# Values and forget gate of the second attention projected token-major ahead of its units

## The edit

The six value projections and the gate are taken out of the sequence and computed in two groups ahead of the units, with the input as stationary operand and the weights as moving one, so that the result is token-major: 384 value columns in the first group, 384 value columns and the 12 gate columns in the second. Each group uses four banks, one for each 128 tokens. The evictions multiply by a factor per token, from a column sum of squares; `vtb`, the transposes and the two-slot `vnb` go, and all values stay in `vnb`. The gate is turned by four transposes. The 14 remaining projections have a new order (`B_IN`), the second memory unit stands one place later in `UNITS`, and `FILL` hands each unit one or two projections. Some tiles move: `qr`, `c3`, `pb`, `ptb`.

```diff
-          ("gate", 1, 1), ("b_qm", 2, 2), ("b_pair", 18, 18), ("b_out", 8, 8), ("b_f1", 44, 44),
+          ("b_v", 6, 0), ("b_in", 14, 14), ("b_out", 8, 8), ("b_f1", 44, 44),
...
+BSETS = ((0, 3), (3, 3), (6, 2))
+NG = 12
+B_IN = [("m", 0), ("k", 0), ("q", 0), ("k", 1), ("q", 1), ("k", 2), ("q", 2), ("m", 1),
+        ("k", 3), ("q", 3), ("k", 4), ("q", 4), ("k", 5), ("q", 5)]
...
-        vnb = at("vnb", [P, 2, TT, P], F32, 64)
-        vtb = at("vtb", [P, S], F32, 68)
+        vnb = at("vnb", [P, TT, TOKW], F32, 64)
+        gl = at("gl", [P, TT, NG], F32, 8)
...
+        bbank = [zb, [*po, ob, st]]
...
-        UNITS = [("mb", 0), ("fx", 0), ("fx", 1), ("mb", 1), ("fx", 2), ("fx", 3), ("fx", 4), ("fx", 5)]
-        FILL = [3, 3, 2, 2, 2, 3, 3, 0]
+        UNITS = [("mb", 0), ("fx", 0), ("fx", 1), ("fx", 2), ("mb", 1), ("fx", 3), ("fx", 4), ("fx", 5)]
+        FILL = [2, 2, 2, 2, 1, 2, 2, 0]
...
ScalarE, ahead of the units
+            value_hi(2)
+            value_hi(3)
+            act.wait_ge(c_sum, 3)
+            nc.scalar.activation(sm[:, 52:56], ob[:, 256:260], ACT.Sqrt, bias=eps, scale=1.0 / D).then_inc(c_root, 1)
+            norm_root(act, 3, rbc[:, :])
+            table(EXP_LN_SET)
+            act.wait_ge(c_rec, 3)
+            for b in range(TT):
+                if b == 0:
+                    act.wait_ge(w_used, C0["b_v"] + 3)
+                nc.scalar.activation(vnb[:, b, :VW], bbank[0][b][:, :VW], ACT.Copy, scale=sm[:, 52 + b:53 + b]).then_inc(b_vn, 1)
+            for i in range(4, 7):
+                value_hi(i)
...
VectorE, ahead of the units
+            value_lo(2)
+            value_lo(3)
+            dve.wait_ge(c_root, 3)
+            nc.vector.reciprocal(sm[:, 52:56], sm[:, 52:56]).then_inc(c_rec, 1)
+            norm_factor(dve, 3, rbc[:, :])
+            for i in range(4, 7):
+                value_lo(i)
+            for b in range(TT):
+                r = sm[:, 52 + b:53 + b]
...
+                nc.vector.tensor_scalar(vnb[:, b, VW:], bbank[1][b][:, :VW], r, None, ALU.mult)
+                nc.vector.tensor_scalar(gl[:, b, :], bbank[1][b][:, VW:VW + NG], r, None, ALU.mult).then_inc(b_vg, 1)
+            value_lo(7)
...
TensorE
-            job(pe, [(c, c, KD)], J0["gate"], J0["gate"], X, XL, ready=(x_lo, X0["kv"]))
-            norm_sum(pe, X0["kv"] + 8, 3)
...
+            def kv_values(g, mid):
+                for i, (k0, nk) in enumerate(BSETS):
+                    n, w = C0["b_v"] + 3 * g + i, VW + NG * g
+                    s = n % 2
+                    pe.wait_ge(w_lo, n + 1)
+                    for k in range(k0, k0 + nk):
+                        if g == 0:
+                            pe.wait_ge(x_lo, X0["kv"] + k + 1)
+                        if k == KD - 1:
+                            mid()
+                        a, b = wh[:, s, (k - k0) * w:(k - k0 + 1) * w], wl[:, s, (k - k0) * w:(k - k0 + 1) * w]
+                        for m in range(TT):
+                            hi, lo = xh[:, k, m * P:(m + 1) * P], xl[:, k, m * P:(m + 1) * P]
+                            dst = bbank[g][m][:, :w]
+                            nc.tensor.matmul(dst, hi, a, start=(k == 0), stop=False)
+                            nc.tensor.matmul(dst, hi, b, start=False, stop=False)
+                            mm = nc.tensor.matmul(dst, lo, a, start=False, stop=(k == KD - 1))
...
+            kv_values(0, kv_sums)
+            pe.wait_ge(po_free, J0["b_v"])
+            pe.wait_ge(c_root, 3)
+            pe.wait_ge(s_root, 4)
+            kv_values(1, replicate)
...
+            pe.wait_ge(b_vg, 2)
+            pe.wait_ge(x_lo, X0["b_q"] + 8)
+            b_blocks(0, 0, KD)
+            pe.wait_ge(b_vg, 4)
+            for b in range(TT):
+                mm = nc.tensor.transpose(st[0:NG, b * P:(b + 1) * P], gl[:, b, :], ident)
+            mm.then_inc(g_turn, 1)
             for j, a, e in share(0, FILL[0]):
-                blocks(pe, "b_pair", j, *(XB if j % 3 == 1 else (X, XL)), a, e)
-            pe.wait_ge(po_free, J0["b_pair"])
+                b_blocks(1 + j, a, e)
+            pe.wait_ge(rep, 2)
...
-            def turn_pair(p):
-                wait(pe, b_vn, p)
-                turn(pe, st, vtb[:, :], po_free, J0["b_pair"] + 3 * p + 3).then_inc(b_vt, 1)
```

More of the change, by code:

```diff
@@ L173, in build @@
         kr = sb("kr", [P, 2, S], F32, ffn_at + 4096)
-        qr = at("qr", [P, 2, S], F32, 82)
+        qr = sb("qr", [P, 2, S], F32, sq_at)
         qmr = at("qmr", [P, 2, S], F32, 4)
-        vnb = at("vnb", [P, 2, TT, P], F32, 64)
-        vtb = at("vtb", [P, S], F32, 68)
-        pb = at("pb", [P, 4, S], F32, 70)
-        ptb = at("ptb", [P, 2, S], F32, 78)
-        c3 = at("c3", [96, S], BF16, 86)
+        vnb = at("vnb", [P, TT, TOKW], F32, 64)
+        gl = at("gl", [P, TT, NG], F32, 8)
+        pb = at("pb", [P, 4, S], F32, 76)
+        ptb = at("ptb", [P, 2, S], F32, 84)
+        c3 = sb("c3", [96, S], BF16, ffn_at)
         fg = at("fg", [32, 4, S], F32, 16)
@@ L237, in build @@
         c_b, c_e, c_l, c_sp, c_sc, c_p = (sem("c_" + n) for n in ("b", "e", "l", "sp", "sc", "p"))
-        b_vt, b_vn = sem("b_vt"), sem("b_vn")
+        b_done, b_vn, b_vg, g_turn = sem("b_done"), sem("b_vn"), sem("b_vg"), sem("g_turn")
         sbs = {n: sem("sb_" + n) for n in ("z", "min", "e", "ln", "sp", "tri", "a", "u", "pv")}
@@ L272, in chunk_width @@
             name = [m for m in C0 if C0[m] <= n][-1]
+            if name == "b_v":
+                g, i = divmod(n - C0["b_v"], 3)
+                return BSETS[i][1] * (VW + NG * g)
             return KH * P if name in ("a_f2", "b_f2") else KD * P
@@ L572, in mix_low @@
                                     ALU.subtract).then_inc(mix_lo, 1)
-        UNITS = [("mb", 0), ("fx", 0), ("fx", 1), ("mb", 1), ("fx", 2), ("fx", 3), ("fx", 4), ("fx", 5)]
-        FILL = [3, 3, 2, 2, 2, 3, 3, 0]
+        UNITS = [("mb", 0), ("fx", 0), ("fx", 1), ("fx", 2), ("mb", 1), ("fx", 3), ("fx", 4), ("fx", 5)]
+        FILL = [2, 2, 2, 2, 1, 2, 2, 0]
         def pair_jobs(u):
-            return sum(FILL[:u]), FILL[u]
+            return 1 + sum(FILL[:u]), FILL[u]
         def unit_tile(u):
@@ L681, in load_one, with load_b_v @@
                 load(stage, C0[stage] + i, C0[stage] + i, i)
+            def load_b_v(i):
+                n = C0["b_v"] + i
+                sp.wait_ge(w_lo, n - 1)
+                sp.dma_start(raw[:, n % 2, :chunk_width(n)], t["w_b_v"][i * P:(i + 1) * P, :chunk_width(n)]).then_inc(w_raw[n % 2], 16)
             def load_stage(stage, per, iters):
@@ L726, in _ @@
             load_stage("a_f2", 4, 4)
[L727 to L730, removed]
+            for i in range(6):
+                load_b_v(i)
+            for i in range(14):
+                load_one("b_in", i)
             load_stage("b_out", 2, 4)
@@ L924, in _, with value_hi @@
             for k in range(KD):
[L925 to L928, removed]
+                x_hi_part(act, X0["b_q"], k, k % 2, col("b_norm1", k), xbh, po_free, J0["b_v"], square=False)
+            def value_hi(i):
+                split_hi(act, C0["b_v"] + i, C0["b_v"] + i, chunk_width(C0["b_v"] + i))
+            value_hi(2)
[11 more added lines that the diff above has]
+                value_hi(i)
             for h in range(2):
@@ L931, in _ @@
                 nc.scalar.copy(vec[:, h * S:(h + 1) * S], lg[h][:, :]).then_inc(rep, 1)
-            table(EXP_LN_SET)
+            value_hi(7)
             def forget_act(t):
                 if t == 0:
-                    act.wait_ge(po_free, J0["gate"] + 1)
-                    nc.scalar.activation(fg[0:12, 1, :], fg[0:12, 0, :], ACT.Identity, bias=par[0:12, ROWS["b_f"]:ROWS["b_f"] + 1]).then_inc(c_b, 1)
+                    act.wait_ge(g_turn, 1)
+                    nc.scalar.activation(fg[0:12, 1, :], st[0:12, :], ACT.Identity, bias=par[0:12, ROWS["b_f"]:ROWS["b_f"] + 1]).then_inc(c_b, 1)
                 if t == 2:
@@ L943, in forget_act @@
                     nc.scalar.activation(fg[0:12, 2, :], fg[0:12, 2, :], ACT.Ln, bias=kf[0:12, K_ONE:K_ONE + 1]).then_inc(c_l, 1)
-            rounds(act, "b_qm", 2, 1, split_hi, lambda it, l, nxt: nxt())
             def project(i):
[L948 to L953, removed]
+                split_hi(act, C0["b_in"] + i + 2, C0["b_in"] + i + 2)
+            project(0)
             for u, (name, it) in enumerate(UNITS):
@@ L960, in behind_b @@
                         forget_act(t)
-                    if name == "fx" and t == 0:
-                        pair_values(it)
                     behind(u, pair_jobs(u), project)(t)
@@ L1297, in _, with value_lo @@
                 x_lo_part(dve, X0["b_q"], k, k % 2, col("b_norm1", k), xbh, xbl, square=False)
[L1299 to L1304, removed]
+            def value_lo(i):
+                split_lo(dve, C0["b_v"] + i, C0["b_v"] + i, chunk_width(C0["b_v"] + i))
+            value_lo(2)
[7 more added lines that the diff above has]
+                r = sm[:, 52 + b:53 + b]
```

(70 more changed lines are left out.)

## The program it belongs to

```python
kvf = rmsnorm(x, kv_norm) @ w_kv                      # 1024 x (768 + 768 + 12)
k_sh = kvf[..., :768].reshape(b, s, 12, 64)
v_sh = kvf[..., 768:1536].reshape(b, s, 12, 64)
f_logit = kvf[..., 1536:] + b_f
log_f_cum = jnp.cumsum(jax.nn.log_sigmoid(f_logit), axis=1)
...
h = rmsnorm(x, b_norm1[j])
z = h @ b_w_q[j]                                      # 1024 x (768 + 256)
q, q_mem = z[..., :768], z[..., 768:]
tok = forgetting_attention(q, k_sh, v_sh, log_f_cum)  # 12 heads, causal, softmax(qk/8 + decay) @ v
mem_o = memory_attention(q_mem, mem, ...)             # 4 heads, 256 memory rows
x = x + jnp.concatenate([tok, mem_o], -1) @ b_w_out[j]
x = x + conv_ffn(rmsnorm(x, b_norm2[j]), ...)
```

## The kernel as it stood

| what | value |
|---|---|
| median of 3 runs | 1521.88 us (1521.29 to 1523.21) |
| profiled execution: its own time, its span | 1525.55 us, 1523.8 us |
| TensorE matmuls busy | 1475.9 us, 97% of the span |
| TensorE weight loads busy | 1160.9 us, 76% |
| VectorE busy | 952.5 us, 63% |
| ScalarE busy | 661.3 us, 43% |
| chain that ended last, by engine | PE 86%, DVE 6%, ACT 5%, issue 2% |
| chain, the largest lines | L353, L354, L355 17% each; L369, L370, L371 5 to 6% each |

### One profiled run, no edit

The page is one execution under the profiler, slowest core; times in us unless marked ns, Lnnn a source line. Parts: engine busy times, 40 slices in busy tenths (PEclk is TensorE's granted clock), DMA queues, the critical chain, the costliest instruction groups (busy, mean ns, idle before and its releaser), DMA issues.

```text
span 1523.8 us, 20153 instructions
## 1 busy us (share of the span) xinstructions
PE 1475.9 (97%) x7096; PEld 1160.9 (76%) x7096; DVE 952.5 (63%) x1467; ACT 661.3 (43%) x1074; POOL 65.3 (4%) x123
## 2 busy tenths in 40 slices
PE   7998899999999999999999999999999999999988
PEld 6866778888888887666667888888888766667767
DVE  6554667777776657555446777777676754456662
ACT  6444344444442234444344444444332445555661
POOL 3000000000001110000000000000111011100000
PEclk9999999999999999999999999999999999999999
DMA  6322122333237732111112332323676311111221
GB/s 220 117 83 97 57 95 96 96 96 96 96 120 241 240 102 83 57 54 45 56 56 83 102 99 93 99 94 112 217 245 208 120 55 56 56 56 57 68 98 55
DMA packets 42899, 159.16 MB, mean 104 GB/s; under 512 B 4884, under 2 KB 5140, under 8 KB 42840
## 3 DMA queue, kind: packets, MB, share of 16 engines
q1 hardware_dynamic: 33480, 126.40, 25.6%
q0 software_dynamic: 8208, 29.89, 6.0%
q10 hardware_dynamic: 1152, 2.10, 0.4%
HBM read 156.27 MB, written 2.10 MB: 104 GB/s over the span
## 4 chain that ended last, share of the span: by engine, by line
PE 86%; DVE 6%; ACT 5%; issue 2%; DMA 0%; SPq 0%; ACTq 0%; DVEq 0%
PE ps L353 17%; PE ps L354 17%; PE ps L355 17%; PE ps L369 6%; PE ps L371 5%; PE ps L370 5%; PE ps L456 2%; PE ps L526 2%; DVE wl L287 2%; PE ps L514 1%; PE ps L1619 1%; ACT wh L281 1%; PE ps L1621 1%; PE ps L1620 1%; PE ps L1844 1%
## 5 line engine op out<-in xcount | busy, mean ns | idle before, releaser
L287 DVE TENSOR_TENSOR wl<-raw,wh 128x1024 fp32r<-128x1024 f32 (+2 forms) x213 | 274.3, 1288 | 128.6 <-ACT wh L281 128.4
L281 ACT CAST wh<-raw 128x1024 fp32r<-128x1024 f32 (+2 forms) x213 | 234.4, 1101 | 275.7 <-PE ps L355 238.6
L353 PE MATMUL ps<-xh,wh 128*128 128x512 f32 x720 | 281.1, 390 | 1.6 <-DVE wl L287 1.6
L355 PE MATMUL ps<-xh,wl 128*128 128x512 f32 x720 | 280.1, 389 | 0.0
L354 PE MATMUL ps<-xl,wh 128*128 128x512 f32 x720 | 280.1, 389 | 0.0
L353 PEld LDWEIGHTS ps<-xh,wh 128*128 128x128 f32 x720 | 135.2, 188 | 31.1 <-DVE wl L287 2.5
L354 PEld LDWEIGHTS ps<-xl,wh 128*128 128x128 f32 x720 | 135.2, 188 | 28.2 <-issue 0.5
L355 PEld LDWEIGHTS ps<-xh,wl 128*128 128x128 f32 x720 | 135.2, 188 | 28.0
L369 PE MATMUL ps<-xh,wh 128*128 128x512 f32 x344 | 148.4, 432 | 2.5 <-DVE wl L287 2.5
L353 PE MATMUL ps<-hth,wh 128*128 128x512 f32 x352 | 136.9, 389 | 0.0
L354 PE MATMUL ps<-htl,wh 128*128 128x512 f32 x352 | 136.9, 389 | 0.0
(11 more groups left out here) (294 smaller groups left out, 2336.8 us busy)
## 6 DMA issues: line engine op xcount, KB each, us to landing
raw<-w_a_f SPq DMA_DIRECT2D x44, 512.0 KB, 3.4
raw<-w_b_f SPq DMA_DIRECT2D x44, 512.0 KB, 3.4
row<-w_c_rows POOLq DMA_DIRECT2D x32, 512.0 KB, 4.5
row<-w_ada_rows POOLq DMA_DIRECT2D x24, 512.0 KB, 4.7
raw<-w_a_f SPq DMA_DIRECT2D x16, 704.0 KB, 4.1
raw<-w_b_f SPq DMA_DIRECT2D x16, 704.0 KB, 4.5
raw<-w_b_pair SPq DMA_DIRECT2D x18, 512.0 KB, 3.4
raw<-w_front SPq DMA_DIRECT2D x16, 512.0 KB, 3.4
```

The source lines that it names most:

```text
L281: nc.scalar.copy(wh[:, s, :width], raw[:, s, :width]).then_inc(w_hi, 1)
L287: nc.vector.tensor_tensor(wl[:, s, :width], raw[:, s, :width], wh[:, s, :width].bitcast(F32), ALU.subtract).then_inc(w_lo, 1)
L353: nc.tensor.matmul(dst, a, h(k), start=(k == 0), stop=False)
L355: mm = nc.tensor.matmul(dst, b, h(k), start=False, stop=(k == total - 1))
```

## On the chip

New time over old: 1.0075, so slower.

The changed kernel takes 1533.66 us (median of 6 runs, 1531.84 to 1537.29) where the kernel before takes 1522.55 us beside it (6 runs, 1521.29 to 1527.37). The ratio is 1.0075, with an interval of 1.0058 to 1.0091: 11 us slower. The forecast was 1517.4 us.

The account below looks back on a forecast made before the run. TensorE was taken to bound the kernel: 44.9 us removed against 36 us added leaves about 9 us, less 4 to 5 us given back by the units, a net gain of 4 to 5 us; likeliest 1517.4 us, range 1511.5 to 1522.5 us.

Parts of the forecast that it names:

- a gain of 4 to 5 us: Whole kernel: net gain after the units' give-back, likeliest time 1517.4 us; faster by over 0.2% given a chance of 0.62.
- TensorE bounds the stage, and work taken from it is worth its spacing: Second attention of the first block: TensorE busy 97% of the span, so a removed matmul saves its spacing, 0.227 us at 512 columns.
- The removed work: TensorE in this stage: seven projections 38.1 us, 24 value transposes 3.8 us, two waits 2.0 and 1.0 us; sum 44.9 us.
- The two value groups with their sums cost 36 us: Added TensorE work: two groups of 96 matmuls 33.7 us, column sums and small transposes 1.3 us, seam waits 1 us.
- The units give back 4 to 5 us: Attention units holding 13 projections, not 18: one-projection memory unit loses 2 to 3 us, four other units about 0.5 us each.
- The strongest way to the other side: Six thinned units lose about 2 us each, seams 2 us more: 14 us against 9, near 1525 us; slower over 0.2%: 0.12.
- the 9 us which the prediction had before it took off what the units give back: This stage: 44.9 us of work and waits removed against 36 us added, about 9 us left.

## Looking back

### Why the prediction was wrong

The prediction gave a gain of 4 to 5 us; the kernel became 11 us slower. The change lies in one stage, eight attention units (six causal ones, two on the memory) with the projections that feed them. The main cause is the order of VectorE's work at the end of each attention unit. In the new order of projections the last one of a unit is the query that the next causal unit needs at once, and VectorE evicts it behind the low part of the old unit's output, which waits for the unit's last value products. TensorE so waits 2.0 to 2.2 us ahead of each of six units, 12.4 us in all, and the lower clock level behind several of these waits costs more. With the query's eviction put ahead of that low part and nothing else changed, the kernel took 1524.9 us instead of 1533.66 us, and the wait fell to 0.6 us. The kernel before with the query moved to the last place of its pair, and nothing else changed, became 11 us slower (1534.13 against 1523.17 us).

Step by step:

- *TensorE bounds the stage, and work taken from it is worth its spacing.* Right as far as it was seen. The removed work was put at 44.9 us: seven projections at 0.227 us a matmul, 24 transposes and two waits. With the query's eviction and then the next unit's first maxima put ahead in VectorE's order, the changed kernel's stage took 214.6 us, 7.3 us less than the 221.9 us before.
- *The two value groups with their sums cost 36 us.* Right. Ahead of the units, in the profiles, the stage grew by 22.7 us, while a gate projection (5.4 us), a query projection for the memory (5.4 us), one block (0.7 us) and a wait (1.0 us) left that part; together about 35 us. So about 9.7 us were to be had, as forecast.
- *The units give back 4 to 5 us, as waits for exponentials, because they hold fewer projections.* This is the step that failed. The waits for exponentials, 3.6 us before, were 4.1 us after, and 1.5 us came for copies of the turned softmax weights: some 2 us of the kind that was named. What came beside them was not in the list at all: 12.4 us of waits for the query. It could be read from the change: before, the value stood last in five of the eight units and was needed later, and its waits came to 2.0 us; in the new order of key and query the query stands last ahead of each causal unit.
- *The clock was not counted.* In the profile after, five stretches of 5 us have a granted clock of 0.66 to 0.69, 8.3 us lost at most; the profile before has none in the units. Four of the five follow a query wait, the fifth a wait of 3.03 us for exponentials. With TensorE kept busy through the query waits by matmuls that nothing reads, the clock stayed at 1.00 behind all of them and the stage shrank by 5.3 us; with the query put first no such stretch was left in the units; with the query put last in the kernel before, three came. So the lower clock behind the query waits is a consequence of them. With the waits filled the median fell by only 2.4 us, since the lower clock came at other places.
- The balance of the stage: 9.7 us of gain, against 12.4 us for the query, 2 us for exponentials and copies, and by subtraction 8 us for the clock, make the 12.8 us by which it grew in the profiles.
- *The strongest way to the other side: the softmax chain sets every step of the thinned units, near 1525 us.* This sum took six thinned units at 2 us each, where the fills name five (two memory units and three causal ones). The direction came true, by another mechanism. With the query put first, waits for exponentials did rise to 9.4 us and the kernel was only level with the one before (ratio 1.0008, 0.9994 to 1.0023). But that too was the seam between the units and not the chain: the next unit's first maxima stood behind the same low part and a weight split of 1.2 us. With these moved behind the maxima as well, the waits for exponentials fell to 1.5 us and the kernel took 1513.73 us, 8.0 us under the kernel before. That is near the 9 us which the prediction had before it took off what the units give back.

How much the two reorderings would bring the kernel before, with its old projections, was not tried, so how much of these 8.0 us belongs to the change itself is not shown.

### What to carry to other kernels

When the items that fill gaps between dependent steps are regrouped, ask which item now comes last ahead of each seam, who needs it first, and what stands ahead of it in the queue of the engine that evicts it; an eviction that is ready must not stand behind one that waits for the end of the unit. A list of waits of the kernel before prices only the waits that it has: for each new order, write down the queue of the helping engines across one seam. Count an idle gap of TensorE dearer than its length, since the matmuls behind it may run at the lower clock, as they did behind four of six here.

### What the runs showed of the hardware

Behind idle gaps of 2.0 to 2.2 us ahead of the causal units came stretches in which matmuls of 512 columns start 0.43 us apart instead of 0.227 us, the lower of the two levels of 1.2 and 2.4 GHz. They came behind four of six gaps alike in length; behind the other two the clock stayed at 1.00. Filling the gaps with work that nothing needs kept the clock up there, and the median was 2.4 us lower (1531.28 against 1533.66 us). The same holds from kernel to kernel: all six profiles have a wait of 1.8 us for a weight split ahead of the first whole projection behind the stage, and the lower clock follows it in four of them and not in the other two. In the ten runs of the kernel with the query put first, the mean granted clock went from 0.999 at 1519.48 us to 0.991 at 1530.36 us: the two executions lie 10.9 us apart, and 0.008 of such a span is some 12 us.
